# Picking an expert block's tokens on column tiles of 32 or 64, with four more idle products around the router

### Which function is being tuned?

```python
h = rms_norm(x, norm_ffn[layer])
# layer 1
logits = (xt @ w_router).astype(F32)
top_val, top_idx = lax.top_k(logits, TOP_K)          # 2 of 8
top_w = jax.nn.softmax(top_val, axis=-1)
# token slots grouped by expert into blocks; for each block xb with expert e:
swiglu(xb, w_gate[e], w_up[e], w_down[e])            # (silu(x @ g) * (x @ u)) @ d
# and the two weighted results of a token are summed and added to x
```

### Which lines change?

In `pick_tokens` each product of 128 columns of `X` is replaced by four of 32 columns where the block is heavy and by two of 64 where it is light. The pieces go one after another to column tiles of the same PSUM region, and the numbers computed are the same. A heavy pick has 64 products for 16, a light one 32 for 16. The idle products go from 2 to 3, from 4 to 5 and from 2 to 4.

```diff
                         turn_h(1, 3)
-                        hold_clock(2)
+                        hold_clock(3)
...
-                hold_clock(4)
+                hold_clock(5)
                 pe.wait_ge(sem("router_parts"), 2)
                 pe.wait_ge(sem("sel_ready"), 1)
...
                 fill(1, "pos", 0, ins)
-                hold_clock(2)
+                hold_clock(4)
...
                 pe.wait_ge(psel_ready, b + 1)
+                cols = 32 if room == CAP else 64
                 for kd in range(KD):
                     for tb in range(TB):
-                        ins = mm(picked_to(kd)[:, 0:room], X[:, tb, kd * P:(kd + 1) * P], R["psel"][:, tb, 0:room], start=tb == 0, stop=tb == TB - 1)
+                        for q in range(0, P, cols):
+                            ins = mm(picked_to(kd)[q:q + cols, 0:room], X[:, tb, kd * P + q:kd * P + q + cols], R["psel"][:, tb, 0:room],
+                                     start=tb == 0, stop=tb == TB - 1)
                     if kd % 4 == 3:
                         ins.then_inc(picked, 1)
```

### What does the profiler show before the change?

How to read it: one execution, slowest core, us unless ns; L and a number is a source line. 1 busy time by engine, 2 the same in 40 slices (tenths; PEclk the granted TensorE clock), 3 DMA queues, 4 the chain that set the end, 5 groups by cost and what they waited for, 6 DMA issues and landing times.

```text
span 1298.4 us, 26040 instructions
## 1 busy us (share of the span) xinstructions
PE 1259.7 (97%) x11419; PEld 852.0 (66%) x11419; DVE 592.4 (46%) x1002; ACT 411.8 (32%) x735; POOL 43.8 (3%) x54
## 2 busy tenths in 40 slices
PE   6999999999999999999999999999999999999977
PEld 5787678888887887778855555555555555555533
DVE  6888987645544988987331212112122120211212
ACT  4444554643443444463311212111121111111100
POOL 0011010100000011010000000000000000000010
PEclk9999999999999999999799999999999999999999
DMA  9434433755543344446789999999999999999996
GB/s 344 158 135 158 162 125 138 273 180 189 185 146 130 138 155 162 163 185 254 315 306 395 419 386 367 413 418 419 418 418 420 394 366 423 417 420 416 420 419 243
DMA packets 58058, 376.22 MB, mean 290 GB/s; under 512 B 6322, under 2 KB 6914, under 8 KB 18004
## 3 DMA queue, kind: packets, MB, share of 16 engines
q1 hardware_dynamic: 56866, 370.17, 72.2%
q0 software_dynamic: 1072, 4.33, 1.0%
q10 hardware_dynamic: 2, 0.00, 0.0%
HBM read 371.07 MB, written 3.41 MB: 288 GB/s over the span
## 4 chain that ended last, share of the span: by engine, by line
PE 82%; DVE 4%; DMA 2%; ACT 1%; SPq 1%; issue 1%; POOL 0%; DVEq 0%; ACTq 0%
PE bank L2062 11%; PE bank L2081 11%; PE bank L1680 8%; PE bank L1681 8%; PE bank L2071 6%; PE bank L2120 5%; PE bank L1981 4%; PE bank L1730 4%; PE bank L2094 3%; PE bank L1958 3%; PE bank L2100 3%; PE bank L2111 3%; PE bank L2018 3%; PE bank L2145 2%; DMA ring<-in_moe 2%; DVE ys L1144 1%
## 5 line engine op out<-in xcount | busy, mean ns | idle before, releaser
L1155 DVE TENSOR_TENSOR w_lo<-raw,w_hi 128x2048 fp32r<-128x2048 f32 (+2 forms) x92 | 201.5, 2202 | 52.5 <-ACT w_hi L843 52.3
L1680 PE MATMUL bank<-w_hi,hT_hi 128*128 128x512 f32 (+1 forms) x528 | 209.3, 396 | 2.4 <-DVE hT_lo L1144 1.6
L1681 PE MATMUL bank<-w_hi,hT_lo 128*128 128x512 f32 (+1 forms) x528 | 205.1, 388 | 0.0
L843 ACT ACTIVATE w_hi<-raw 128x2048 fp32r<-128x2048 f32 (+2 forms) x92 | 169.1, 1847 | 88.5 <-PE bank L1730 42.7
L2062 PE MATMUL bank<-ring,hT_block 128*32 128x256 f32 (+1 forms) x2816 | 195.8, 374 | 0.0
L2081 PE MATMUL bank<-ring,hT_block 128*64 128x256 f32 (+1 forms) x1296 | 151.5, 377 | 5.2 <-DMA ring<-in_moe 5.1
L1561 DVE TENSOR_TENSOR both_k<-bank,odd_k 64x256 f32<-64x256 f32 (+1 forms) x44 | 18.1, 410 | 266.9 <-ACT odd_k L1077 266.9
L2062 PEld LDWEIGHTS bank<-ring,hT_block 128*32 128x32 f32 x2816 | 89.7, 110 | 68.6 <-issue 24.8
L1086 ACT ACTIVATE act_T<-bank 128x128 f32<-128x128 f32 (+1 forms) x88 | 26.8, 304 | 336.5 <-PE bank L2145 336.5
L2081 PEld LDWEIGHTS bank<-ring,hT_block 128*64 128x64 f32 x1296 | 89.1, 137 | 65.1 <-issue 19.1
L1565 DVE TENSOR_TENSOR act_moe<-silu_moe,bank 64x256 f32<-64x256 f32 (+1 forms) x88 | 36.7, 417 | 201.3 <-ACT silu_moe L1078 199.9
(11 more groups left out here) (286 smaller groups left out, 1507.8 us busy)
## 6 DMA issues: line engine op xcount, KB each, us to landing
ring<-in_moe SPq DMA_DIRECT2D x232, 1024.0 KB, 15.5
raw<-in_mix SPq DMA_DIRECT2D x56, 1024.0 KB, 4.8
raw<-in_dense SPq DMA_DIRECT2D x30, 1024.0 KB, 4.8
ring<-in_moe SPq DMA_DIRECT2D x16, 768.0 KB, 20.4
ring<-in_moe SPq DMA_DIRECT2D x8, 512.0 KB, 19.5
filters<-in_moe SPq DMA_DIRECT2D x2, 1024.0 KB, 9.9
gate_slots<-in_moe SPq DMA_DIRECT2D x2, 1024.0 KB, 11.1
ring<-in_moe SPq DMA_DIRECT2D x8, 256.0 KB, 17.2
```

What stands on the lines that cost most here:

```text
L843: nc.scalar.activation(HI[:, split_slot, 0:width], RAW[:, raw_slot, half:half + width], ACT.Copy)\
L1155: vec.tensor_tensor(LO[:, split_slot, 0:width], RAW[:, raw_slot, half:half + width], HI[:, split_slot, 0:width].bitcast(F32), ALU.subtract ...
L1680: mm(out_, left[0], right[0], start=start, stop=False)
L1681: mm(out_, left[1], right[1], start=False, stop=False)
```

### What were the times without the change?

| | us |
|---|---|
| median of 3 runs | 1300.02 (1299.54 to 1300.07) |
| the profiled execution | 1300.21 |
| its span, first to last instruction | 1298.4 |
| TensorE busy in the span | 1259.7 (97%) |
| VectorE, ScalarE busy | 592.4, 411.8 |
| picks (L2018), 256 instructions, each 275 to 421 ns | 635.7 to 1207.1 us from the start |

### Faster or slower?

Run time went down by 0.8%.

| | before | after |
|---|---|---|
| median, us | 1299.97 (1299.54 to 1300.07, 4 runs) | 1289.34 (1288.35 to 1291.01, 4 runs) |
| profiled execution, us | 1300.21 | 1291.01 |
| its span | 1298.4 | 1289.1 |
| picks, first to last start | 635.7 to 1207.1 | 635.5 to 1195.4 |

The ratio is 0.992, with a 95% interval of 0.9903 to 0.9937: 10.6 us faster, where 12.7 were forecast; 1289.34 lies in the stated range. The profiled execution of after gained 9.2 us.

The account below looks back on a forecast made before the run. TensorE was taken to set the time up to about 1055 us, the transfers after. The front's 6.5 us plus the later picks' 6.2 made 12.7 us off 1300.02, so 1287.3 us, range 1284.8 to 1294.0 us.

Parts of the forecast that it names:

- The first case: Whole kernel: clock stays at 2.4 GHz behind the router, picks run like the neighbouring turnings; 1287.3 us, chance 0.42.
- The front: Router to first gate-up products: with the clock kept and a tiled first pick, 6.5 us gained.
- The pace of the tiled picks: Picks, judged by neighbouring turnings of activations: heavy 2.74 us, gaining 1.0; light 2.1 us, gaining 1.6.
- The fourth and fifth rival: Picks limited by instruction issue: fourth, floor 38.7 ns, 1295.1 us with clock kept, 0.08; fifth, 54 ns, 1307.2 us, 0.06.
- The switches between array shapes: Around each pick: switching tiling costs about the same before and after, taken as even, 0.1 us either way.
- The cover of the last two picks: Picks for blocks 6 and 7: their 2.6 us count nothing, covered by the wait for weights at 1245 us.
- The shorter cover of the activations: Later picks: shorter picks cover less of ScalarE's and VectorE's work on the last chunk, but no new wait appears.
- The transfers follow: 770 to 805 and 1020 to 1060 us: transfers run earlier as TensorE does, nearer 418 GB/s.
- the sixth rival: Transfers do not follow, only later picks before 805 us count, 2.6 instead of 6.2 us; 1290.9 us with clock kept; 0.08.
- the later picks: Picks for blocks 1 to 5, before 1055 us: three heavy at 1.0 and two light at 1.6, 6.2 us.
- the room suffices: Transfers before 1055 us have slack for the later picks' gains: 2.6 against 6.3 us, 3.6 against 5.2.
- clock lost: Behind the router: second rival, clock falls but is back by the first pick, front gains 3.2 us; 1290.6 us, 0.30.

Follow-up runs that it names:

- e12: The change with 32 columns for light picks too (128 instructions); 1294.34 us.
- e8: The change with 64 columns for heavy picks too (64 instructions instead of 128); 1288.75 us.
- e4: The change, but with the picks for blocks 6 and 7 in one piece; 1288.89 us.
- e1: The change's picks on column tiles, with the idle products of the kernel before (2, 4, 2); 1289.59 us.
- e11: The change with 64 columns for every pick and 2 idle products ahead of the first pick instead of 4; 1286.95 us.
- e7: The change, but with the picks for blocks 3 and 4 in one piece; 1289.90 us.
- e6: The change with 2 idle products ahead of the first pick instead of 4; 1288.11 us.
- e5: The kernel before once more, unchanged; nine runs at 1293.4 to 1295.7 us and three at 1299.8 to 1300.6.
- e2: The change's idle products (3, 5, 4) alone, every pick in one piece of 128 columns as before; 1295.00 us.
- e10: The kernel before with one idle product more between the router's halves (3, 4, 2), picks in one piece; 1294.51 us.

### Why was the prediction right, and where its sizes were off?

The first case was the forecast, clock kept and picks like their neighbours, and its steps hold one by one:

- **The front.** 6.5 us forecast, 6.50 measured at `filters` (646.01 to 639.51). Counting from 633.10, idle products to 635.5, pick 2.18 for 2.1 us. What made this gain is another matter, below.
- **The pace of the tiled picks**, read off the turnings: 2.77 us for 2.74 heavy, 2.02 for 2.1 light. The 96 rows of the neighbour instead of 128 made no difference. The fourth and fifth rival, a floor of 38.7 or 54 ns, are false: 128 instructions run at 21.7 ns (2.77/128) and in e12 at 13.9. The Trainium skill, "TensorE: Matmul & The Clock Gate", section "Wait — 56ns, not 53.3ns?", has some 25 ns as the least distance between two starts; the 21.7 and 13.9 ns show that this does not hold across column tiles. The switches between array shapes, taken as even within 0.1 us: in e8 a heavy pick on 64 columns takes 2.80 us inside a heavy block, whose products stand on 32, and 2.64 us inside light ones, whose products stand on 64, so 0.15 if the switches are what differs. The prediction's count of them overlooked the pick for block 4, which with 32 columns stands in a heavy block and switches nothing.
- **The cover of the last two picks** (e4): right. **The shorter cover of the activations**: right, no new wait.
- **The transfers follow** where there was room: right, as the ledger's last column shows; the sixth rival is false as it was put.

**The term that was mis-sized is the later picks: 6.2 us forecast.** The lead grew by 2.57 us from block 1 to block 6 (9.06 - 6.49) in after's profile. Two things are missing in the sum. The one is the idle inside block 4's pick: 4.67 instead of 2.74 us, 1.9 us. It was asked in the fourth rival whether short instructions could be fed, but as a pace for all of them and not as a stop at the seam between two fetched packets; e8 removes it. The other is the waits for weights near the ends of blocks 2 and 5: the lead at block 3 is 7.74 and should be 7.47 + 1.70 = 9.17, so 1.43 us went, and 0.59 on the way to block 6 (7.95 + 1.70 = 9.65 against 9.06). The step that failed there is the sentence that the room suffices. It counted how much earlier the transfers could run; it took "no wait at all" for slack, when the next slab may have been only just in time. How much is lost differs between executions and not with the lead: in block 2 e1, e4 and e11 lost nothing, e7 and e6 0.2 and 0.5 us, e8 1.1. After and e4 are the same program up to block 6, and e4's profile has none of the loss that after's has between 843 and 851 us. Why the arrival differs so is open.
These terms make 1.9 + 1.4 + 0.6 = 3.9 us, where the profile missed the forecast by 12.7 - 9.2 = 3.5. It is the slowest of after's four executions; the median missed by 2.0 us, so the typical execution loses less, and the stop of 1.9 us, which every profile with these 128 instructions shows, is the part that is sure to be there.

**What was compared.** The forecast of the clock was made against a profile in which it had fallen, and all four runs of before were such. The case "clock kept" against "clock lost" was treated as a property of each kernel. e5 shows that before has both. Against its executions without a fall, 1294.6 us, the change gains 5.3 us, 0.4%; against those with one, 10.6. That all four of before's executions had the fall has a chance of (38/85)^4, 4%: it is by luck that the measured gain came near the 12.7 us, half of which is the price of a fall that before has in some executions only. The forecast of the time itself, 1287.3 for 1289.34 us, does not hang on that. Nor does the first pick's new form show in this front: against e5's profile `filters` starts 0.14 us earlier (639.65 to 639.51), since the 1.5 us that the pick is shorter are used up by the two idle products ahead of it (0.8 us) and by a start of the counting that was 0.58 us later in this execution (633.10 against 632.52). The idle products by themselves turn two groups into one (e2, e10) and give nothing where the clock would have stayed: 1295.0 against 1294.6.
Of the three places, only the first product is shown to earn its keep, and that in the untiled kernel. With two products fewer behind the counting the median is 1.2 us lower (e6). The one ahead of the counting was not tested alone; e10 keeps the clock without it.

### What carries over to other kernels?

Before a clock or any other threshold is argued from one trace, run the kernel often enough to see whether its times have two groups; the cheapest cure may be one idle product in a gap that exists anyway. Matmuls that are paced by the loading of full-width weights with few columns moving gain by column tiles, but take the widest tile that is no slower, since a long burst of short instructions can outrun their fetching where it meets the seam between two packets of them. Look for stops "waiting for nothing" at a fixed step in the instruction count before blaming the pace. And where two engines hand the bound to each other, "waits for nothing" is not slack: ask for the margin in both directions.

### What did the runs show of the hardware that was not expected?

- In one and the same kernel the granted clock fell to 0.50 behind the router in 38 of 85 executions by their times, borne out by the mean clock of the 81 for which it is on record (0.992 or 0.993 against 0.994 to 0.999), and by profile for one with and one without. It costs 5.35 us. One product of 0.46 us more, ahead of the router's second half, left no run of 12 with it.
- Matmuls on column tiles of 32 with 64 columns moving start every 13.9 ns on average, weights loaded for each.
- After 104 to 123 such instructions in a row TensorE can stand idle for 1.6 to 2.4 us; with 128 instructions per heavy pick at block 4 in every profile, with 64 in neither of two. All nine stops of 0.8 us and more that the profiles put down to issue end at the same remainder, 193, of the instruction number by 256, 2.36 to 2.50 us after the last 16 KB packet of instructions started.
- After idles of 2.42 and 2.00 us between bursts the granted clock fell (e12, 0.83 over the 10 us); after 1.67 us it did not (after, 1.00).
